# A fused two-block model pass: input loading, lambda chain, norm sums and the first recurrence head rearranged

**Profiler page.** The page is one execution under the profiler, slowest core; times in us unless marked ns, Lnnn a source line. Parts: engine busy times, 40 slices in busy tenths (PEclk is TensorE's granted clock), DMA queues, the critical chain, the costliest instruction groups (busy, mean ns, idle before and its releaser), DMA issues.

```text
span 2291.2 us, 28737 instructions
## 1 busy us (share of the span) xinstructions
PE 2256.0 (98%) x10202; PEld 1814.9 (79%) x10202; DVE 1230.7 (54%) x1819; ACT 868.1 (38%) x1088; POOL 863.5 (38%) x188
## 2 busy tenths in 40 slices
PE   7999999999999999899999999999999999999998
PEld 6788887777888887788887888887777787888887
DVE  6999988566332236778766232236555413232233
ACT  5343454423221224565644122224555523221223
POOL 3444444433444444232224444444311233444442
PEclk9999999999999999999999999999999999999999
DMA  5222332423222323121122323222211132222322
GB/s 191 92 90 90 98 100 82 132 80 102 92 92 92 106 90 97 55 74 55 55 70 89 104 93 97 92 92 64 79 32 37 37 92 92 92 92 92 102 91 101
DMA packets 230134, 200.76 MB, mean 88 GB/s; under 512 B 12592, under 2 KB 225072, under 8 KB 229808
## 3 DMA queue, kind: packets, MB, share of 16 engines
q1 hardware_dynamic: 229056, 196.51, 27.4%
q10 hardware_dynamic: 1008, 3.31, 0.4%
HBM read 195.60 MB, written 4.19 MB: 87 GB/s over the span
## 4 chain that ended last, share of the span: by engine, by line
PE 79%; issue 14%; POOL 4%; DVE 2%; ACT 1%; POOLq 0%; DVEq 0%; ACTq 0%
PE ps L1614 15%; PE ps L1616 15%; PE ps L1615 15%; PE ps L1647 8%; PE ps L1648 7%; PE ps L1649 7%; POOL w_lo L511 4%; PE ps L1919 2%; PE ps L2111 2%; PE ps L2088 2%; PE ps L2089 2%; PE ps L2100 1%; PE ps L1623 0%; PE ps L1624 0%; PE ps L1625 0%
## 5 line engine op out<-in xcount | busy, mean ns | idle before, releaser
L511 POOL TENSOR_TENSOR w_lo<-raw,w_hi 128x2048 fp32r<-128x2048 f32 x184 | 863.3, 4692 | 1399.1 <-ACT w_hi L525 1399.1
L525 ACT ACTIVATE w_hi<-raw 128x2048 fp32r<-128x2048 f32 x184 | 351.7, 1911 | 694.2 <-PE ps L1616 440.2
L1614 PE MATMUL ps<-XH,w_hi 128*128 128x512 f32 x1136 | 450.0, 396 | 0.0
L1616 PE MATMUL ps<-XH,w_lo 128*128 128x512 f32 x1136 | 448.8, 395 | 0.0
L1615 PE MATMUL ps<-XL,w_hi 128*128 128x512 f32 x1136 | 448.7, 395 | 0.0
L1615 PEld LDWEIGHTS ps<-XL,w_hi 128*128 128x128 f32 x1136 | 212.9, 187 | 52.8 <-issue 0.7
L1614 PEld LDWEIGHTS ps<-XH,w_hi 128*128 128x128 f32 x1136 | 212.9, 187 | 52.5 <-issue 0.7
L1616 PEld LDWEIGHTS ps<-XH,w_lo 128*128 128x128 f32 x1136 | 212.9, 187 | 52.2
L1269 DVE TENSOR_TENSOR X<-X,ps 128x512 f32 x72 | 49.4, 686 | 339.9 <-PE ps L1616 176.8
L687 ACT ACTIVATE FH<-tmp 128x512 f32 (+1 forms) x96 | 60.8, 633 | 372.1 <-DVE tmp L1255 372.1
L1255 DVE SCALAR_TENSOR_TENSOR tmp<-ps,rst 128x512 f32<-128x512 f32 x96 | 66.4, 691 | 250.8 <-PE ps L1616 234.0
(11 more groups left out here) (362 smaller groups left out, 3621.8 us busy)
## 6 DMA issues: line engine op xcount, KB each, us to landing
raw<-in_mlp_w_down SPq DMA_DIRECT2D x68, 512.0 KB, 4.3
raw<-in_w SPq DMA_DIRECT2D x64, 512.0 KB, 4.1
raw<-in_mlp_w_up SPq DMA_DIRECT2D x64, 512.0 KB, 4.4
raw<-in_w_in SPq DMA_DIRECT2D x56, 512.0 KB, 4.6
raw<-in_mla_w_o SPq DMA_DIRECT2D x16, 512.0 KB, 5.0
raw<-in_w_b_out SPq DMA_DIRECT2D x16, 384.0 KB, 4.0
raw<-in_w_a_out SPq DMA_DIRECT2D x8, 512.0 KB, 4.4
raw<-in_w_o SPq DMA_DIRECT2D x8, 512.0 KB, 4.3
```

Of the source, the lines that this page charges most:

```text
L511: pool.tensor_tensor(w_lo[:, s], raw[:, s], w_hi[:, s].bitcast(F32), ALU.subtract)\
L525: act.activation(w_hi[:, s], raw[:, s], ACT.Copy).then_inc(hi_done, 1)
L1614: pe.matmul(dst, his[k], xh[k], start=start and k == 0, stop=False)
L1616: mm = pe.matmul(dst, los[k], xh[k], start=False, stop=stop and k == n - 1)
```

**Starting point.**

| measure | value |
| --- | --- |
| time, median of 3 runs | 2292.45 us (2290.16 to 2293.61) |
| profiled execution, its own time | 2292.95 us |
| span of the profile | 2291.2 us |
| TensorE matmul, busy | 2256.0 us, 98% of the span, 10202 matmuls |
| TensorE weight load, busy | 1814.9 us, 79% |
| VectorE, busy | 1230.7 us, 54% |
| ScalarE, busy | 868.1 us, 38% |
| GpSimd, busy | 863.5 us, 38% |
| moved by DMA | 200.76 MB, mean 88 GB/s |

**Reference program.**

```python
def first_block(x, ...):
    h = rms_norm(x, g_mix)
    z = einsum("bsd,de->bse", h, w_in) + b_in
    va, ga, xb, gb, sa, sb = split(z)
    u = causal_depthwise_conv(va * sigmoid(ga), conv_a_w, conv_a_b)     # 31 taps
    u = silu(layer_norm(u, ln_g, ln_b))
    y_a = u @ w_a_out
    v = rg_lru(causal_depthwise_conv(xb, conv_b_w, conv_b_b), ..., lam) # lam -> softplus(-lam)
    y_b = (v * gelu(gb)) @ w_b_out
    m = sigmoid(sa) * y_a + sigmoid(sb) * y_b
    x = x + m @ w_o
    x = x + square(relu(rms_norm(x, g_mlp) @ w_1)) @ w_2
    return rms_norm(x, g_final)

def hgrn2_mixer(xn, ...):            # per head, g = log forget, b = cumsum(g)
    q = silu(xn @ w_q); forget = lb + (1 - lb) * sigmoid(xn @ w_f); k = 1 - forget; v = xn @ w_i
    scores[t, s] = sum_d q[t] * k[s] * exp(b[t] - b[s])   for s <= t
    o = scores @ v + (q * exp(b)) @ state;  state = exp(b_last) * state + (k * exp(b_last - b))^T @ v
    return (rmsnorm(o) * silu(xn @ w_g)) @ w_o
```

**Modification.**

- **Start.** The four quarters of x (256 columns each) are issued on ScalarE's DMA queue, not SyncE's. The vector table is split: its first 64 columns (with g_mix) follow the first quarter of x on ScalarE's queue, the rest goes on SyncE's queue behind the first weight chunk. ScalarE loads its table of functions by hand before its first activation, and the later load is left out. The first weight chunk is rounded in two halves, and the first matmuls wait for the first half alone; two more of them run before the low-half products.
- **Lambda chain.** VectorE makes it before it waits for the inverse norm, not between the inverse norm and the scaling of the first columns; its exponential on ScalarE moves forward likewise. The order of VectorE's two operations per x tile changes.
- **LayerNorm sums.** The matmul of the mean moves from the end of w_b_out's tile j=1 into tile 2 (before k=3); that of the variance from the end of tile 3 into tile 4 (before k=6).
- **w_o.** The signal that its output banks are free is given before w_a_out's results are taken in, not after.
- **First HGRN head.** VectorE makes the level-0 products before it evacuates the second pair of gates (`rest_dve`), the other levels after it; on ScalarE the rounding of the chunk 2h+4 comes after the next head's gates.

Renamed semaphores (five entries of `taken_over`, and `gains_in`) are left out of the diff.

```diff
@@ -367,13 +368,6 @@
         @block.sync
         def _(sp):
             sp.dma_start(ident[:], a["ident"]).then_inc(ident_in, 16)
-            sp.dma_start(vec[:], a["vectors"]).then_inc(consts_in, 16)
-
-            def load_x(h):
-
-                cols = slice(h * 256, h * 256 + 256)
-                sp.dma_start(x_tm[:, :, cols], a["x"][:, :, cols].rearrange("b (t p) d -> p (b t) d", p=P)).then_inc(x_in[h], 16)
-
             def slot_free(c):

                 sp.wait_ge(lo_done, c + 1)
@@ -406,10 +400,12 @@
                     sp.dma_start(raw[:, s, h * 7 * P:(h + 1) * 7 * P], a["bands"][i][:, h * 7 * P:(h + 1) * 7 * P])\
                         .then_inc(raw_in[s], 16)

-            load8(0, 0, w_in, 0)
+            v = raw[:, 0].rearrange("p (k n) -> p k n", k=8)
+            for h in range(2):
+                sp.dma_start(v[:, 4 * h:4 * h + 4], w_in[512 * h:512 * h + 512, 0:256].rearrange("(k p) n -> p k n", p=P))\
+                    .then_inc(raw_in[0] if h else s_("w_half"), 16)
             sp.dma_start(ones[:], a["ones"]).then_inc(consts_in, 16)
-            for h in range(4):
-                load_x(h)
+            sp.dma_start(vec[:, 64:], a["vectors"][:, 64:]).then_inc(consts_in, 16)
             for c, (kind, i) in enumerate(Z_ORDER):
                 if c == 0:
                     continue
@@ -525,29 +521,41 @@
                 act.activation(w_hi[:, s], raw[:, s], ACT.Copy).then_inc(hi_done, 1)


-            split_hi(0, 0)
-            act.wait_ge(consts_in, 32)
+            def load_x(h):
+
+                cols = slice(h * 256, h * 256 + 256)
+                act.dma_start(x_tm[:, :, cols], a["x"][:, :, cols].rearrange("b (t p) d -> p (b t) d", p=P)).then_inc(x_in[h], 16)
+
+            load_x(0)
+            act.dma_start(vec[:, 0:64], a["vectors"][:, 0:64]).then_inc(gains_in, 16)
+            for h in range(1, 4):
+                load_x(h)
+            act.preload_act_table_set(LN_EXP)
+            act.wait_ge(s_("w_half"), 16)
+            act.wait_ge(halves, 2)
+            act.sem_inc(raw_in[0], 16)
+            act.activation(w_hi[:, 0, 0:1024], raw[:, 0, 0:1024], ACT.Copy).then_inc(s_("w_first"), 1)
+            act.wait_ge(raw_in[0], 32)
+            act.activation(w_hi[:, 0, 1024:2048], raw[:, 0, 1024:2048], ACT.Copy).then_inc(hi_done, 1)
+            act.wait_ge(gains_in, 16)
             act.sem_inc(s_("z_evac"), 4)
             for k in range(KD):
                 act.wait_ge(s_("x_turned"), k + 1)
                 act.activation(XHU[:, k], ps[:, X_BANKS[k]], ACT.Copy, scale=col("g_mix", k)).then_inc(s_("xu_hi"), 1)
             split_hi(1, 1)
+            act.wait_ge(s_("lam_abs"), 2)
+            act.activation(small[:, 24:36], small[:, 12:24], ACT.Exp, scale=-1.0).then_inc(s_("lam_e"), 1)
             act.wait_ge(s_("x_fm"), KD)
             act.dma_start(x_keep, X[:]).then_inc(s_("x_kept"), 16)
             n = "n_mix"
             for b in range(TB):
                 act.activation(GA[:, 2 * b:2 * b + 2].rearrange("p a t -> p (a t)"), x_tm[:, b], ACT.Square,
                                accum_out=small[:, 96 + b:97 + b]).then_inc(sig(n, "sq"), 1)
-            act.preload_act_table_set(LN_EXP)
             act.wait_ge(*at(n, "sq", TB))
             act.activation(small[:, 100:104], small[:, 96:100], ACT.Ln, bias=col("eps"), scale=1.0 / D)\
                 .then_inc(sig(n, "ln"), 1)
             act.wait_ge(*at(n, "ln", 1))
             act.activation(small[:, 104:108], small[:, 100:104], ACT.Exp, scale=-0.5).then_inc(sig(n, "inv"), 1)
-
-
-            act.wait_ge(s_("lam_abs"), 2)
-            act.activation(small[:, 24:36], small[:, 12:24], ACT.Exp, scale=-1.0).then_inc(s_("lam_e"), 1)


             ev = s_("z_evac")
@@ -803,10 +811,10 @@
                 act.activation(HV[:, n].rearrange("p b v -> p (b v)"), ps[:, 5], ACT.Copy).then_inc(s_("h_v"), 1)
                 act.wait_ge(s_("h_kt"), h + 1)
                 act.activation(HKT[:].rearrange("p b d -> p (b d)"), ps[:, 7, 0:384], ACT.Copy).then_inc(s_("h_kt_c"), 1)
+                if more:
+                    gates_act(h + 1)
                 if first:
                     split_hi(2 * h + c + 4, 0)
-                if more:
-                    gates_act(h + 1)
                 out_gate_act(h, n)
                 if more:
                     decays_act(h + 1, 1 - n)
@@ -967,6 +975,26 @@
         @block.vector
         def _(dve):
             dve.memset(XBR[:, :, 0:4], 0.0).then_inc(s_("pads"), 1)
+            dve.wait_ge(gains_in, 16)
+
+            def low_half(k):
+
+                dve.wait_ge(s_("xu_hi"), k + 1)
+                dve.scalar_tensor_tensor(XLU[:, k], ps[:, X_BANKS[k]], col("g_mix", k), XHU[:, k].bitcast(F32), ALU.mult,
+                                         ALU.subtract).then_inc(s_("xu_lo"), 1)
+
+            def keep_x(k):
+
+                dve.tensor_copy(X[:, k], ps[:, X_BANKS[k]]).then_inc(s_("x_fm"), 1)
+
+            for k in range(4):
+                low_half(k)
+            for k in (0, 1):
+                keep_x(k)
+            for k in range(4, KD):
+                low_half(k)
+            for k in range(2, KD):
+                keep_x(k)
             dve.wait_ge(consts_in, 32)
             lam = Count(dve, "lam_abs")
             chain = Count(dve, "chain")
@@ -975,34 +1003,6 @@
             lam.put(dve.tensor_scalar(nl, col("lam", 0, 12), -1.0, None, ALU.mult))
             lam.wait()
             lam.put(dve.tensor_tensor(ab, nl, col("lam", 0, 12), ALU.max))
-
-
-            def low_half(k):
-
-                dve.wait_ge(s_("xu_hi"), k + 1)
-                dve.scalar_tensor_tensor(XLU[:, k], ps[:, X_BANKS[k]], col("g_mix", k), XHU[:, k].bitcast(F32), ALU.mult,
-                                         ALU.subtract).then_inc(s_("xu_lo"), 1)
-
-            def keep_x(k):
-
-                dve.tensor_copy(X[:, k], ps[:, X_BANKS[k]]).then_inc(s_("x_fm"), 1)
-
-            for k in (0, 1):
-                low_half(k)
-            for k in (0, 1):
-                keep_x(k)
-            for k in (2, 3, 4, 5):
-                low_half(k)
-            for k in (2, 3):
-                keep_x(k)
-            for k in (6, 7):
-                low_half(k)
-            for k in (4, 5, 6, 7):
-                keep_x(k)
-            dve.wait_ge(*at("n_mix", "inv", 1))
-            for b in range(TB):
-                dve.tensor_scalar(tmp[:, 0, b * P:(b + 1) * P], ident[:], small[:, 104 + b:105 + b], None, ALU.mult)\
-                    .then_inc(s_("r_diag"), 1)
             lc = chain
             dve.wait_ge(s_("lam_e"), 1)
             lc.put(dve.tensor_scalar(sm, e, 2.0, None, ALU.add))
@@ -1024,7 +1024,10 @@
             dve.scalar_tensor_tensor(ch, rr, -8.0, nl, ALU.mult, ALU.add).then_inc(s_("ch_done"), 1)
             dve.wait_ge(s_("ch_done"), 1)
             dve.tensor_scalar(e, ch, 2.0, None, ALU.mult).then_inc(s_("ch_done"), 1)
-
+            dve.wait_ge(*at("n_mix", "inv", 1))
+            for b in range(TB):
+                dve.tensor_scalar(tmp[:, 0, b * P:(b + 1) * P], ident[:], small[:, 104 + b:105 + b], None, ALU.mult)\
+                    .then_inc(s_("r_diag"), 1)
             dve.wait_ge(*at("n_mix", "mean", 1))
             dve.tensor_copy(rst[:, 1], ps[:, 7]).then_inc(s_("r_row"), 1)
             dve.wait_ge(s_("r_row"), 1)
@@ -1211,6 +1214,8 @@
                 dve.wait_ge(s_("uh_done"), k + 1)
                 dve.tensor_tensor(XL[:, k], CO[:, k], XH[:, k].bitcast(F32), ALU.subtract).then_inc(s_("ul_done"), 1)
             out_b(range(5, KD))
+            dve.wait_ge(s_("yb_evac"), KD)
+            dve.sem_inc(sig("wo", "x"), 4)
             for j in range(4):
                 for t in (2 * j, 2 * j + 1):
                     dve.wait_ge(halves, half_at(FIRST["ya"] + j, t % 2))
@@ -1226,8 +1231,9 @@
             def residual(n, c, per, banks_free, m, after, banks=(0, 1, 2, 3) * 2, closed=None):

                 xs = sig(n, "x")
-                dve.wait_ge(*banks_free)
-                dve.sem_inc(xs, 4)
+                if banks_free is not None:
+                    dve.wait_ge(*banks_free)
+                    dve.sem_inc(xs, 4)
                 for k in range(KD):
                     if closed is not None and k < 4:
                         dve.wait_ge(*closed(k))
@@ -1290,7 +1296,7 @@
                 dve.wait_ge(*at(n, "inv", 1))

             dve.wait_ge(s_("x_back"), 16)
-            sum_scaled("wo", 2, (s_("yb_evac"), KD), "n_mlp0", "g_mlp")
+            sum_scaled("wo", 2, None, "n_mlp0", "g_mlp")
             dve.tensor_tensor(small[:, 48:56], col("g_final", 0, 8), col("hgrn_norm_2", 0, 8), ALU.mult)\
                 .then_inc(s_("f_gain"), 1)
             dve.tensor_tensor(small[:, 80:88], col("hgrn_lb_logits_2", 0, 8), col("hgrn_lb_logits_2", 8, 8), ALU.subtract)\
@@ -1408,16 +1414,19 @@
                 dve.wait_ge(s_("h_kd_e"), h + 1)
                 dve.tensor_tensor(HKD[:, n], HKD[:, n], HK[:], ALU.mult).then_inc(s_("h_kd"), 1)

```

(41 more changed lines are left out.)

**Estimate beforehand.** TensorE, busy 98% of the span, was taken as the bound, so its waits and the halved clock after longer ones count. Terms: 6 + 4 + 8.5 + 2 - 2 = 18.5 us faster, 2274 us, range 2266 to 2283.

**Outcome.** The kernel needs nearly the same time, 0.34% less.

| | before | after |
| --- | --- | --- |
| time, median | 2292.52 us | 2283.82 us (2283.26 to 2286.33) |
| profiled execution, its own time | 2292.95 us | 2286.33 us |
| span of the profile | 2291.2 us | 2284.5 us |
| TensorE matmul, busy | 2256.0 us | 2254.2 us |

The change makes the kernel 8.7 us faster: ratio 0.9966, 95% interval 0.9956 to 0.9975. Forecast were 18.5 us. The profiled execution of after is 2.5 us above the median, so of the 8.7 us the two traces show 6.7.

A forecast was written before the change was run, and what follows sets the result against it.

The forecast's parts named there:

- The w_o stage: TensorE's 3.4 us wait at w_o goes away; with its slow stretch at half clock, 6 us.
- The last low halves of M: At w_o, the signal comes before the last tiles, whose low halves are needed only at k=6 and 7.
- The start: Scaling wait gone, 4 us, and x not queueing behind 1.4 MB, 2 us of the 10.0 us wait.
- The wait for the scaled first columns: At the start, the 2.1 us wait goes since the lambda chain no longer precedes the scaling: 4 us.
- x on a queue of its own: At the start, x need not queue behind 1.4 MB; the first weight chunk must still land and be rounded: 2 us.
- The sum of 6 us: The start's two terms together: 4 us for the scaling wait and 2 us for x.
- The first head: Earlier level-0 products miss the first split, level 1 may wait a little: 6 us of the 6.9 us wait, 2.5 us of clock.
- the 2.5 us put down for the clock: In the first head, the part of the 8.5 us expected from the granted clock, halved after longer waits.
- The LayerNorm sums: Mean's wait only becomes more w_lo waiting; variance some 6 us later likely brings a new wait: 2 us subtracted.
- the mean's 1.0 us wait: In the LayerNorm sums, about 1 us that only turns into more waiting for w_lo, whose wait is 2.6 us.

**Why the prediction was right in direction and wrong in size.**

**The measured cause.** The kernel is 8.7 us faster (18.5 us were forecast) because three waits of TensorE, which is busy 98% of the time, went away or shrank. Put alone into the kernel before, the early signal that w_o's banks are free gives 5.3 us, the lambda chain ahead of the inverse norm (with its exponential and the table load moved forward) 4.2 us, and the new order of the first recurrence head 2.8 us: 12.3 us together. The late variance takes 2.3 us of that back (the changed kernel takes 2283.82 us, and 2281.49 us with the variance's matmul in its old place). The remaining 1.3 us are not clear of noise, as each single gain is known to about 2 us either way; the traces show a side effect at the start that would cover them, below.

**The w_o stage, right.** Forecast were 6 us: the 3.4 us wait plus a stretch in which the granted clock is 0.50. With the signal alone the kernel got 5.3 us faster, and this stage got 6.4 us shorter in its trace; at 498 us ten matmuls fit in 2 us at a granted clock of 1.00 where there had been six at 0.50. The last low halves of M were in time, as forecast. The share of the clock is partly luck: in the kernel with the lambda chain alone the same 3.4 us wait was followed by a granted clock of 1.00, and the stage took 2.7 us less than in the kernel before.

**The start, right for the scaling, wrong for x, and short of the sum.** The wait for the scaled first columns was put at 4 us and gave 4.2 with the lambda chain moved alone. In the kernel before, seven small operations of that chain stood ahead of the scaling and took 5.73 us beside a GpSimd split; ahead of the norm they take 1.41 us (kernel before, then changed kernel):

```profile
32.00 5.73 DVE L1019 SCALAR_TENSOR_TENSOR small<-small 128x12 f32<-128x12 f32 x7
```

```profile
27.89 1.41 DVE L1019 SCALAR_TENSOR_TENSOR small<-small 128x12 f32<-128x12 f32 x7
```

For x on a queue of its own 2 us were added, of a 10.0 us wait, and this step failed: with x put back on SyncE's queue the first product with weights starts at 12.60 us, against 12.62, and the time does not differ within the intervals. The forecast took the queueing behind 1.4 MB for the limit. The first quarter does land at 4.9 us instead of 10.0, but the second lands at 10.8 us: x and the weights share 338 to 364 GB/s from 6 to 14 us in both kernels. And ScalarE rounds the whole first weight chunk, until 11.0 us, before it takes the first transposed tile. With x back on SyncE's queue the order is turned round: the weights are rounded by 7.9 us and x arrives at 9.5. The sum of 6 us also missed a side effect. Counted from GpSimd's second split, which leaves out when x arrived, the full change had gained 1.7 us on the kernel before by 110 us, as had all three traces of its variants, and the lambda chain alone 4.1 us. In the full change VectorE makes lambda's absolute value after the tiles of x; ScalarE waits 5.0 us for it, and the squares for the norm, behind it in ScalarE's order, start at 26.96 us instead of 24.14. The next rounding and its split come late with them (the split at 33.68 us), while VectorE normalises: two operations that take 1.40 us with lambda alone take 3.62 us beside it. From there on the rounding and the splits are 2.4 us later than with lambda alone, and TensorE waits 1.3 us at 62 us for the fifth weight chunk's w_lo, which it doesn't there. That this order costs the 2.4 us was read from traces and not tried by itself.

**The first head, the step that failed most: 8.5 us forecast, 2.8 us measured alone.** The forecast was that the level-0 products, made earlier, would miss the first split, and that nearly all of TensorE's 6.9 us wait for them would go, with a little left at level 1: 6 us, and 2.5 us for the lower clock behind it. The reading of the old wait was right, by the trace of the kernel before: level-0 products that take 0.42 us otherwise took 3.57 and 4.71 us beside two splits.

```profile
935.98 11.77 POOL L511 TENSOR_TENSOR w_lo<-raw,w_hi 128x2048 fp32r<-128x2048 f32 x2 [12.71 <-ACT w_hi L525]
```

```profile
939.84 3.57 DVE L1419 TENSOR_TENSOR HE<-HE,HK 128x256 f32<-128x256 f32 x1
943.33 4.71 DVE L1420 TENSOR_TENSOR HE<-HE,HQ 128x256 f32<-128x256 f32 x1
```

The early products were done in 0.43 us each. What failed was that only a little would be left to wait for behind them. The 6.9 us wait turned into three, in the changed kernel's trace:

```profile
931.37 7.81 POOL L507 TENSOR_TENSOR w_lo<-raw,w_hi 128x2048 fp32r<-128x2048 f32 x1 [12.69 <-ACT w_hi L521]
```

```profile
934.71 0.69 DVE L1409 TENSOR_TENSOR HVF<-ps,HR 128x512 f32<-128x512 f32 x1
...
935.90 3.56 DVE L1426 TENSOR_TENSOR HE<-HE,HK 128x256 f32<-128x256 f32 x1
```

```profile
939.24 0.50 PE L1657 MATMUL ps<-XH,w_hi 128*128 128x512 f32 x1 [1.06 <-POOL w_lo L507]
...
946.22 1.97 PE L1930 MATMUL ps<-HE 128*128 128x64 f32 x8 [3.02 <-DVE HP L1361]
```

The split takes 7.81 us instead of the usual 4.6, as if it began its work only at 934.6 us: up to then VectorE runs products with both inputs in SBUF. VectorE then turns to PSUM (line 1409), and its next SBUF product, which takes 3.56 us instead of 0.42, ends 0.3 us behind the split's end at 939.2 us. This agrees with the Trainium skill, "SBUF — State Buffer", section "SBUF: two separate sides": the port pair that VectorE and GpSimd share is locked for whole instructions and not split. TensorE waits 1.4 us for HVF behind the products that were put first (0.8 before), 1.1 us for this split, and 3.0 us at level 2, which may start only when VectorE has copied out the diagonal and then level 0, whose bank it takes. These copies (lines 1358 and 1361) stand behind all level products and the next head's gates:

```profile
944.28 0.68 DVE L1348 TENSOR_TENSOR HF<-ps,HR 128x512 f32<-128x512 f32 x1
944.87 0.72 DVE L1358 COPY_PREDICATED HP<-masks,ps 128x512 f32<-128x512 uint8 x1
945.72 1.02 DVE L1361 COPY_PREDICATED HP<-masks,ps 128x256 f32<-128x256 uint8 x2
```

That is 5.5 us, against 7.7 before. Behind the 3.0 us wait the granted clock fell to 0.50 again in this trace, and from split to split the head gained 1.4 us. With the head's order alone the clock stayed at 1.00 behind the same wait, and the head gained 3.2 us in that trace: the 2.5 us put down for the clock were won in one trace and not in the other.

Nor was the 3.0 us wait the true limit. With the copies made early, between the level products, the wait went, and the kernel became 5.9 us slower than the changed one (2289.69 us): the gates of head 1 came 3 us later, their chain over ScalarE (sigmoid, rounding of a weight chunk, table load, logarithm) delayed the scan, and the last copy of head 0 stands behind that scan. In this head VectorE's order serves both the copies and the next head's chain, and a forecast that follows one wait of TensorE doesn't see it.

**The LayerNorm sums, right in kind and close in size.** The forecast took off 2 us for the two matmuls that were moved later. It was right that the mean's 1.0 us wait would only feed the wait for w_lo (2.6 us before, 4.6 after), and right that the variance would come too late for the rounding that tile 6 needs (1.7 us wait, 2 forecast). Putting the variance back gained 2.3 us in the times. In the changed kernel's trace the stage lost 4.0 us, in two traces of variants with the same late sums 3.6 and 2.7 us, and with the variance back none. Not forecast was that the variance's matmuls (1.02 us) had cost nothing while they stood in the shadow of the w_lo wait of tile 4: with the variance back in its place that wait is 3.6 us, in the changed kernel it is 4.6, and the matmuls are done later in working time. The rest is a longer stretch at half clock behind the longer wait: to about 417 us in the changed kernel's trace, to about 414 us with the variance back. It was not tried by itself.

**What to carry to other kernels.**

Before a wait of the bottleneck engine is priced as won, walk every in-order queue that the moved instructions pass: what now stands behind them, and which wait ends next. Here the three gains, taken one at a time, were worth 12.3 us and the change 8.7. The largest part of the difference is a weight chunk's rounding behind the late variance (2.3 us); the squares behind lambda's late first operations are the likely rest. Next to an existing wait the variance's matmuls of 1.0 us cost nothing here; inside working time they did.

**What the runs showed of the hardware.**

The clock behind a wait varies from run to run. The 3.0 us wait at level 2 was followed by a granted clock of 0.50 (946 to 952 us) in the changed kernel, while the kernel before with only the head's order changed had the same 3.0 us wait and stayed at 1.00 in this head:

```profile
948.00:950.00 2.00, 2.00 (x6) 0.50 0.00 0
```

```profile
952.00:954.00 2.00, 1.79 (x12) 1.00 0.00 0
```

The 3.4 us wait at w_o was followed by 0.50 in the kernel before (496 to 502 us), and by 1.00 in the kernel with the lambda chain alone, where the wait ended at 491.1 us:

```profile
492.00:494.00 2.00, 2.00 (x11) 1.00 0.00 0
```

A 2.1 us wait in the kernel before was followed by 0.50 at 42 to 44 us, the lower of the clock's two levels (1.2 and 2.4 GHz). In the kernel before, the clock fell behind the 2.6 us wait at w_b_out and the 3.4 us wait at w_o, and these stages took 1.3 and 2.7 us more than in the trace with the lambda chain alone, where it fell behind neither. The executions of one kernel spread by 1 to 4 us, and among the seven of the changed kernel the slowest (2286.33 us) has a mean granted clock of 0.996 and the fastest (2283.26 us) 0.998. A part worth 2 us is therefore read more safely from the start times of matching instructions, with the clock beside them, than from one total.
